# Two weight tiles of a pair take each normed tile as it comes, and the first attention's rotated scores come from stacked operands

### Which function is being tuned?

```python
h_lat = rmsnorm(x_lat, norm_mix[layer]) * (1 + sc1) + sh1      # the same for the context and before each feed-forward

def mla_mixer(h_ctx, h_lat, ctx_queries, w_down, q_norm, kv_norm, w_uq, w_ukv, w_o):
    qa_c, kva_c, kr_c = mla_down(h_ctx, w_down)
    qa_l, kva_l, kr_l = mla_down(h_lat, w_down)
    k_c, v_c = mla_kv(kva_c, kr_c, kv_norm, w_ukv, None)
    k_l, v_l = mla_kv(kva_l, kr_l, kv_norm, w_ukv, rope)        # 128 plain columns and 64 rotated ones per head
    q_l = mla_q(qa_l, q_norm, w_uq, rope)
    k_all, v_all = concatenate([k_c, k_l]), concatenate([v_c, v_l])
    o_l = attend(q_l, k_all, v_all)                             # 8 heads, softmax over 768 keys
    return o_l @ w_o

def conv_ffn(h, w_up, conv_w, conv_b, w_down):
    g, u = jnp.split(h @ w_up, 2, axis=-1)
    return (jax.nn.silu(dwconv(g, conv_w) + conv_b) * u) @ w_down
```

### What was edited?

In a stage that begins with a norm, the products of both weight tiles of the first pair (in the feed-forward projections those of the gate and up halves of the first tile) are issued for each normed tile in turn, into different banks, and both products are signalled after the last normed tile. In the first attention the rotated query of a head is stacked on 128 partitions, its rounded part on one half and its remainder on the other, and multiplied with a key that has the rounded part on both halves, then with one that has the remainder on the first half and zeros on the second: two passes where there were three. To make the stack, ScalarE and VectorE work on 64 partitions at a time, and eight transfers within the core move halves to the other partitions. The project_act function is edited in the same way as project_conv, and the second attention passes its operands in a new form with the same products.

```diff
+def passes(stationary, moving):
+
+    (sh, sl), (mh, ml) = stationary, moving
+    return [(sh, mh), (sh, ml), (sl, mh)]
...
-def project_as_normed(k, pe, norm, parts, psum_of, segs, col=0, width=P):
+def project_as_normed(k, pe, norm, outs, segs, width=P):
     for kk in range(DT):
         pe.wait_ge(norm.ready, kk + 1)
-        at = kk * width + col
-        for s, (t0, n) in enumerate(segs):
-            last = three_passes(k, psum_of(s), [w[:, at:at + P] for w in parts], k.h_pair.tokens(kk, t0, t0 + n),
-                                kk == 0, kk == DT - 1)
-    return last
+        lasts = []
+        for parts, psum_of, col, alone in outs:
+            at = kk * width + col
+            for s, (t0, n) in enumerate(segs):
+                last = three_passes(k, psum_of(s), [w[:, at:at + P] for w in parts], k.h_pair.tokens(kk, t0, t0 + n),
+                                    kk == 0 and (alone or t0 > 0), kk == DT - 1, skip_group_check=True)
+            lasts.append(last)
+    return lasts
...
@@ -1000,15 +1011,18 @@
                 keep_running(k)
 
             def turn(i, first):
+                outs = []
                 for p in range(2):
-                    psum_of = lambda s: k.pair(p)[:, segs[s][0]:segs[s][0] + segs[s][1]]
+                    psum_of = lambda s, p=p: k.pair(p)[:, segs[s][0]:segs[s][0] + segs[s][1]]
                     pe.wait_ge(stream.ready[p], i + (stream.base + 1))
                     pe.wait_ge(taken[p], i + 1)
-                    if norm and first and p == 0:
-                        last = project_as_normed(k, pe, norm, stream.parts[p], psum_of, segs)
+                    if norm and first:
+                        outs.append((stream.parts[p], psum_of, 0, True))
                     else:
-                        last = project(k, stream.parts[p], DT, k.h_pair, psum_of, segs)
-                    last.then_inc(product[p], 1)
+                        project(k, stream.parts[p], DT, k.h_pair, psum_of, segs).then_inc(product[p], 1)
+                if outs:
+                    for p, last in enumerate(project_as_normed(k, pe, norm, outs, segs)):
+                        last.then_inc(product[p], 1)
 
             if later:
                 for i in range(turns):
@@ -1126,10 +1140,11 @@
                     gate_of = lambda s: gate(p, *segs[s])
                     up_of = lambda s: up(p)[:, segs[s][0]:segs[s][0] + segs[s][1]]
                     if kind == "first" and p == 0:
-                        project_as_normed(k, pe, norm, stream.parts[p], gate_of, segs, 0, 2 * P)
+                        outs = [(stream.parts[p], gate_of, 0, True), (stream.parts[p], up_of, P, False)]
+                        project_as_normed(k, pe, norm, outs, segs, 2 * P)[1].then_inc(product[p], 1)
                     else:
                         project(k, stream.parts[p], DT, k.h_pair, gate_of, segs, 0, 2 * P)
-                    project(k, stream.parts[p], DT, k.h_pair, up_of, segs, P, 2 * P).then_inc(product[p], 1)
+                        project(k, stream.parts[p], DT, k.h_pair, up_of, segs, P, 2 * P).then_inc(product[p], 1)
                     if kind in ("sum both", "sum one"):
                         beside.sum(pe, i, p, kind == "sum both")
 
...
                 for t0, n in key_segs:
-                    queries, keys = queries_of(h, a), keys_of(h, t0, t0 + n)
-                    for i, (one, other) in enumerate(zip(queries, keys)):
-                        last = three_passes(k, scores(u)[:, t0 - lo:t0 - lo + n], one, other, i == 0, i == len(keys) - 1)
+                    products = products_of(h, a, t0, t0 + n)
+                    for i, (queries, keys) in enumerate(products):
+                        last = nc.tensor.matmul(scores(u)[:, t0 - lo:t0 - lo + n], queries, keys, start=i == 0,
+                                                stop=i == len(products) - 1)
                 last.then_inc(scored, 1)
 
             def value(m, part):
...
@@ -2436,7 +2455,9 @@
             in_turns(dve, turns, turn)
 
 
-def rotate_and_values(k, parts, cos, sin, scratch, plain, names, v, x, at):
+def rotate_and_values(k, queries, stacked, spare, key, kr, cos, sin, scratch, names, v, x, at):
+
+
 
 
 
...
@@ -2446,7 +2467,18 @@
     raw, w = k.plain(at, kt, width), Pair(k, at + kt * width, at + 2 * kt * width, kt, width)
     partner, summed, rounded, left = (k.sem(s) for s in ("partner", "summed", "rounded", "left"))
     landed, w_high, w_ready, product, cut, taken = (k.sem(s) for s in ("landed", "w_high", "w_ready", "product", "cut", "taken"))
+    halved, moved, zeroed = (k.sem(s) for s in ("halved", "moved", "zeroed"))
     tiles = [(half, j) for half in range(2) for j in range(n_tiles)]
+    upper, lower = slice(0, 64), slice(64, 128)
+    wholes = list(queries) + [key[:, CTX:T]]
+    stacked, spare_plain = stacked.rearrange("p n (a t) -> p n a t", t=CTX), spare.bitcast(F32)
+    stacked_plain = stacked.bitcast(F32)
+
+    def in_two(y):
+        return y.rearrange("p (a t) -> p a t", t=CTX)
+
+    def pieces(n):
+        return slice(2 * n, 2 * n + 2)
 
     def sums(m):
         return k.bank(4 + m % 4, width)
@@ -2454,14 +2486,27 @@
     with k.block() as block:
         @block.sync
         def _(sp):
+            def move(n):
+                sp.wait_ge(halved, n + 1)
+                sp.dma_start(stacked_plain[lower, 2 * n], spare_plain[upper, pieces(n)]).then_inc(moved, 16)
+                sp.dma_start(stacked_plain[upper, 2 * n + 1], spare_plain[lower, pieces(n)]).then_inc(moved, 16)
+
             for half, name in enumerate(names):
                 if half:
                     sp.wait_ge(w_ready, kt)
                 sp.dma_start(raw, k.dram[name].rearrange("p (k n) -> p k n", n=width)).then_inc(landed, 16)
+                for n in range(2 * half, 2 * half + 2):
+                    move(n)
+            sp.wait_ge(moved, 16 * 2 * len(queries))
+
+        @block.gpsimd
+        def _(pool):
+            pool.memset(kr.low_plain[lower, 0, :], 0.0).then_inc(zeroed, 1)
+            pool.wait_ge(zeroed, 1)
 
         @block.tensor
         def _(pe):
-            for n, (y, *out) in enumerate(parts):
+            for n, y in enumerate(wholes):
                 if n >= 4:
                     pe.wait_ge(summed, n - 3)
                 nc.tensor.matmul(k.bank(n % 4), k.const("rot_gqa"), y, start=True, stop=True).then_inc(partner, 1)
@@ -2481,11 +2526,14 @@
                 for kk in range(kt):
                     nc.scalar.copy(w.high[:, kk, :], raw[:, kk, :]).then_inc(w_high, 1)
 
-            for y, high, high_plain, low in plain:
-                nc.scalar.copy(high, y).then_inc(rounded, 1)
-            for n, (y, high, high_plain, low) in enumerate(parts):
+            nc.scalar.copy(kr.high[:, 0, 0:CTX], key[:, 0:CTX]).then_inc(rounded, 1)
+            for n, y in enumerate(wholes):
                 act.wait_ge(summed, n + 1)
-                nc.scalar.copy(high, y).then_inc(rounded, 1)
+                if n < len(queries):
+                    nc.scalar.copy(spare[lower, pieces(n)], in_two(y)[lower])
+                    nc.scalar.copy(stacked[upper, 2 * n], in_two(y)[upper]).then_inc(rounded, 1)
+                else:
+                    nc.scalar.copy(kr.high[:, 0, CTX:T], y).then_inc(rounded, 1)
                 if n == 1:
                     weights(0)
             act.wait_ge(left, 1)
@@ -2500,29 +2548,34 @@
         def _(dve):
             chain = Chain(dve, k.sem("chain"))
 
-            def split_off(n, y, high, high_plain, low):
-                dve.wait_ge(rounded, n + 1)
-                return nc.vector.tensor_tensor(low, y, high_plain, ALU.subtract)
+            def key_low(a, b, n):
+                dve.wait_ge(rounded, n)
+                return nc.vector.tensor_tensor(kr.low[upper, 0, a:b], key[upper, a:b], kr.high_plain[upper, 0, a:b], ALU.subtract)
+
+            def query_low(n):
+                y = in_two(queries[n])
+                dve.wait_ge(rounded, n + 2)
+                nc.vector.tensor_tensor(spare[upper, pieces(n)], y[upper], stacked_plain[upper, 2 * n], ALU.subtract)
+                nc.vector.tensor_tensor(stacked[lower, 2 * n + 1], y[lower], spare_plain[lower, pieces(n)], ALU.subtract).then_inc(halved, 1)
 
             def weights(half):
                 for kk in range(kt):
                     dve.wait_ge(w_high, kt * half + kk + 1)
                     nc.vector.tensor_tensor(w.low[:, kk, :], raw[:, kk, :], w.high_plain[:, kk, :], ALU.subtract).then_inc(w_ready, 1)
 
-            todo = list(plain) + list(parts)
-            for n, (y, *out) in enumerate(parts):
+            for n, y in enumerate(wholes):
                 chain.link(nc.vector.tensor_tensor(scratch, y, cos, ALU.mult))
                 dve.wait_ge(partner, n + 1)
                 chain.link(nc.vector.tensor_tensor(y, k.bank(n % 4), sin, ALU.mult))
                 nc.vector.tensor_tensor(y, y, scratch, ALU.add).then_inc(summed, 1)
```

(55 more changed lines are left out.)

### What did one profiled run look like?

One profiled execution on the slowest core, in us unless ns is written; L12 is line 12 of the kernel. 1 busy time (PEld: TensorE's weight loads), 2 busy tenths in 40 slices (PEclk: granted clock), 3 DMA queues, 4 the chain that ended last, 5 costly groups with the idle time before them and its releaser, 6 DMA issues. The chain is left out here.

```text
span 3185.8 us, 37854 instructions
## 1 busy us (share of the span) xinstructions
PE 2916.5 (92%) x14226; PEld 2335.3 (73%) x14226; DVE 1732.7 (54%) x2452; ACT 1207.2 (38%) x1617; POOL 182.2 (6%) x159
## 2 busy tenths in 40 slices
PE   7999999789999899898998999989878899899996
PEld 3854877678888888776777887867645677777775
DVE  3855635545677343435644433352366554788886
ACT  4210313233222232433334443244424432477774
POOL 0000002000011000000000000000000000122220
PEclk9999989899999999998999999999979998999998
DMA  6500320112345142110012221212100013799996
GB/s 243 167 20 10 110 93 2 47 73 93 113 163 172 59 142 90 40 48 16 1 47 86 94 102 62 98 60 93 66 8 1 1 66 131 282 362 360 351 347 240
DMA packets 79469, 362.86 MB, mean 114 GB/s; under 512 B 13554, under 2 KB 17427, under 8 KB 54772
## 3 DMA queue, kind: packets, MB, share of 16 engines
q1 hardware_dynamic: 61204, 310.89, 27.1%
q0 software_dynamic: 18144, 50.36, 4.7%
HBM read 360.67 MB, written 16.25 MB: 118 GB/s over the span
## 5 line engine op out<-in xcount | busy, mean ns | idle before, releaser
L305 PE MATMUL ps<-rounded,rounded 128*128 128x512 f32 (+3 forms) x3700 | 1383.0, 374 | 142.8 <-DVE rounded L2351 23.7
L306 PE MATMUL ps<-rounded,rounded 128*128 128x512 f32 (+3 forms) x3700 | 1341.5, 363 | 0.0
L307 PE MATMUL ps<-rounded,rounded 128*128 128x512 f32 (+3 forms) x3700 | 1339.5, 362 | 0.0
L305 PEld LDWEIGHTS ps<-rounded,rounded 128*128 128x128 f32 (+1 forms) x3700 | 708.8, 192 | 330.2 <-issue 114.5
L307 PEld LDWEIGHTS ps<-rounded,rounded 128*128 128x128 f32 (+1 forms) x3700 | 710.0, 192 | 107.8
L306 PEld LDWEIGHTS ps<-rounded,rounded 128*128 128x128 f32 (+1 forms) x3700 | 711.0, 192 | 94.7
L284 DVE TENSOR_TENSOR rounded<-work,rounded 128x1024 fp32r<-128x1024 f32 (+3 forms) x224 | 306.4, 1370 | 757.3 <-ACT rounded L280 757.1
L280 ACT CAST rounded<-work 128x1024 fp32r<-128x1024 f32 (+3 forms) x224 | 260.7, 1166 | 709.4 <-PE ps L307 606.9
L3663 DVE TENSOR_TENSOR rounded<-work,rounded 128x2048 fp32r<-128x2048 f32 x138 | 309.7, 2286 | 70.5 <-ACT rounded L3491 70.5
L3491 ACT CAST rounded<-work 128x2048 fp32r<-128x2048 f32 x138 | 259.3, 1914 | 77.0 <-PE ps L307 77.0
L291 PE MATMUL ps<-cst 128*128 128x256 f32 x562 | 155.2, 437 | 35.5 <-PEq L171 35.5
(11 more groups left out here) (502 smaller groups left out, 2466.1 us busy)
## 6 DMA issues: line engine op xcount, KB each, us to landing
work<-in_moe SPq DMA_DIRECT2D x138, 1024.0 KB, 7.3
work<-in_ffn_up SPq DMA_DIRECT2D x44, 1024.0 KB, 4.8
work<-in_ada_w POOLq DMA_DIRECT2D x80, 512.0 KB, 4.1
work<-in_ffn_down SPq DMA_DIRECT2D x66, 512.0 KB, 3.4
work<-in_ada_w SPq DMA_DIRECT2D x4, 2048.0 KB, 25.1
work<-in_w_out SPq DMA_DIRECT2D x16, 512.0 KB, 3.4
work<-in_w_gates SPq DMA_DIRECT2D x16, 512.0 KB, 3.5
work<-in_w_in_hy SPq DMA_DIRECT2D x12, 512.0 KB, 4.6
```

The costliest lines, as they stand in the source:

```text
L305: k.nc.tensor.matmul(out, sh, mh, start=start, stop=False, **more)
L306: k.nc.tensor.matmul(out, sh, ml, start=False, stop=False, **more)
L307: return k.nc.tensor.matmul(out, sl, mh, start=False, stop=stop, **more)
```

### What were the times without the change?

| | before |
|---|---|
| median of 3 runs | 3187.65 us (3185.14 to 3188.2) |
| the profiled execution, time | 3187.8 us |
| the profiled execution, span | 3185.8 us |
| TensorE busy | 2916.5 us, 92% |
| VectorE busy | 1732.7 us, 54% |
| ScalarE busy | 1207.2 us, 38% |
| mean granted TensorE clock | 0.954 |

### What did the forecast say?

The prediction took TensorE to set the pace where the change acts: 13 us from the normed stages plus 9.5 from the first attention, less 2 for split copies, gave 20.5 us, so 3167 us, between 3157 and 3179.

### What happened to the run time?

New time over old: 0.989, so faster.

The changed kernel took 3150.89 us (median; 3147.75 to 3152.27), the kernel before 3187.93 beside it: a ratio of 0.989, with a 95% interval from 0.9869 to 0.991. That is 37 us faster; the two profiled spans differ by 40.5.

The account below looks back on a forecast made before the run.

Parts of the forecast that it names:

- the one that priced the first attention: First attention: each of 32 units loses one 512- and one 256-column product, 0.23 + 0.12 us, 11 us; 9.5 counted.
- VectorE could follow: First attention: VectorE waits 11.0 us for TensorE in 20 units, 0.55 each, so it can keep up with shorter units.
- The normed stages: Five stages after a norm: both weight tiles' products on each normed tile fill TensorE's waits; 13 us gained in sum.
- The hole after the first pair: In three of five normed stages TensorE newly waits for the next weight tile: about 3 us, some 5 in first projection.
- The feed-forward projections: Normed stages without a hole, since their other pair follows: gains of 5 and 3 us.
- the second block: Its query and key projection, a normed stage: 2 us gained.
- the first projection: Normed stage where VectorE also runs the convolution before the bank is free: hole of some 5 us, gain 0.
- lower clock in the down projection: Latent down projection: 2 us taken off because low-clock stretches, partly hidden in waits, will cost time in full; 3 us gained.
- The split copies: Copies of rotated queries on 64 partitions, ahead of the values: about 2 us added.

### Why was the prediction wrong?

The forecast was 3167 us, 20.5 us faster, and not below 3157; the kernel took 3150.9, 37 us faster. The direction held. The step that failed is the one that priced the first attention: "In the first attention each of 32 units loses one 512- and one 256-column product ... 11 us", of which 9.5 were counted. From the first score to the next stage the attention became 25.3 us shorter. The columns that went were priced rightly. What the step put at nothing is the changes of row shape that went with them, 0.76 us of TensorE's time in each unit, and a stretch at the lower clock of about 10 us at the start.

**The main cause: the change took away the switches between products of 128 and of 64 rows.** In the kernel before a unit, one head and 128 queries, made three products over 128 rows, three over 64, three over 128, three over 64 and then the value products over 128: four switches. Starts in its timeline are 0.20 us apart ahead of a switch and 0.23 behind it, where 0.12 is usual. The stacked operands have 128 rows throughout. With the switches gone but a third pass kept, over 128 rows, the kernel took 3151.9 us; with three passes over 64 rows, which brings the shapes of before back, it took 3178.5; and with these same 64-row products ordered so that a unit has two switches instead of four it took 3157.1. Paces per unit were 4.09, 4.62 and 4.20 us. The Trainium skill, in "TensorEngine Tiling (Array Packing)", section "Tiling Modes", lists under its key properties "Mode switching requires drain: Changing tiling mode (not just tile) drains the TensorE". The traces agree in that every switch takes time, about 0.2 us here; that it is a drain they do not show.

**The dropped pass and the switches overlap.** With two passes over 64 rows, so with four switches, the kernel took 3159.6 us at a pace of 4.25: there the pass is worth 0.37 us a unit, close to the 0.35 of the forecast. Without switches it is worth about 1 us in all. Taking away the switches alone gives nearly the whole gain, dropping the pass alone about half of it (13.1 of the attention's 25.6 us), and both together about 1 us more than the switches alone, as VectorE then sets the pace.

**The second part is a stretch at the lower clock.** In the three kernels that mix the shapes with four switches a unit from the first unit on (before, and with two or three passes over 64 rows; one trace of each), TensorE was granted 1.2 GHz for 20 to 24 us at the start of attention. It did not fall there in the kernels without a switch, nor with two switches a unit, nor when the first head alone was free of them. This last kernel took 3168.1 us against 3178.5, so the stretch costs about 10 us. What came ahead of the fall was a 1.7 us gap and the first unit's products up to its second or third switch, 1.4 to 2 us of them; the gap alone did not bring it. That the short stops at the early switches bring it is the reading that fits; their number, their place and the order of the products are not told apart, and the cause of the fall stays open.

**What the forecast read, and what it missed.** It took the recorded distance within a run of one shape as the price of every product, and never looked across a change of shape. The recorded lengths could not tell: 0.50 against 0.40 us looks like a start-up cost, and no idle time is reported.

**VectorE could follow, as forecast, and now sets the pace together with ScalarE.** The forecast read from VectorE's waits that it had 0.55 us a unit to give; the pace fell by 0.52, from 4.61 to 4.09, and there it stopped. VectorE's wait for scores is 0.0, its one large wait is for ScalarE's exponential, and TensorE waits about 1 us in every second unit for VectorE's remainders. That is also why a third pass over 128 rows is free.

**The normed stages came out as forecast in sum, and that is luck.** In these stages the change issues the products of both first weight tiles on each normed tile as it comes. The forecast was 13 us; with only the stacked scores the kernel took 3161.4 us, so they are worth 10.5 by the medians, 12.6 by the spans. The single stages missed in both directions. The hole after the first pair was 1.43 us in the latent down projection, not 3, and the full clock was granted there throughout, so it gave 6.1 us in place of 3. The feed-forward projections, which have no hole, gave 7.0 and 4.2 in place of 5 and 3. In the second block the hole was 4.6 us and took the whole gain, and behind it the next weight tile's 24 products took 8.35 us at a granted clock of 0.64 where they had taken 5.61 at 1.00: the stage became 2.7 us longer, not 2 shorter. In the first projection TensorE waited 7.5 us for the convolution to free its bank, not 5. Half a microsecond of gain was left, but the next 24 products took 5.26 us at a granted clock of 0.50 in place of 2.87 at 1.00, and the stage became 2.0 us longer where no change was forecast. The forecast took 2 us off for lower clock in the down projection; the lower clock came in these two stages instead and cost about 2.7 and 2.4 us.

**The split copies cost more than the 2 us forecast.** From the first rotation to the first score the stage took 37.1 us in place of 32.9. An operation on 64 partitions takes as long as one on 128 (0.69 us for 512 columns on VectorE, 0.62 on ScalarE), so a query needs two operations where it needed one, on both engines. With four more of them VectorE finished the last rotated key 2.7 us later, counted from the first rotation. The other 1.6 us lie in the value products behind it: after a wait of 2.5 us twelve of them took 6.1 us at a granted clock of 0.72, where they had taken 4.5 at 1.00.

### What carries over to other kernels?

Count the changes of row shape along TensorE's stream and look at the distance between starts across them: a run of 64-row passes among passes over 128 costs two switches, and reordering the same products to halve the switches gave 21 us here, about half of it by a stretch at the lower clock that went too. Before filling the rows or dropping passes, see who sets the pace next, for one pass more was free once VectorE and ScalarE did. Products interleaved behind a norm help most where other work follows at once; where the consumers only start when both products end, the hole and the lower clock behind it can eat the gain.

### What did the runs show of the hardware?

A switch between 128-row and 64-row products costs about 0.2 us, half of it ahead and half behind, in records that show TensorE busy throughout. The same stops, four to a unit, in the first units of a stage went with 20 to 24 us at the lower clock, though the steady part with the same four stops in 4.6 us ran at the full one. Behind holes of 4.6 and 7.5 us the next 24 products ran at a granted clock of 0.64 and 0.50; behind one of 1.43 us they ran at the full clock.
